# The value sum of a causal attention stage in three parts instead of four

**Profile.** How to read it: one execution, slowest core, us unless ns; L and a number is a source line. 1 busy time by engine, 2 the same in 40 slices (tenths; PEclk the granted TensorE clock), 3 DMA queues, 4 the chain that set the end, 5 groups by cost and what they waited for, 6 DMA issues and landing times. The chain is left out here.

```text
span 3189.3 us, 31118 instructions
## 1 busy us (share of the span) xinstructions
PE 2886.8 (91%) x11737; PEld 1931.0 (61%) x11737; DVE 1776.9 (56%) x2931; ACT 884.8 (28%) x1527; POOL 665.4 (21%) x408
## 2 busy tenths in 40 slices
PE   5999888978689989999987999969999979999968
PEld 1444444547456567667776999957788854444456
DVE  6643019999576586656622555545865423554353
ACT  1111012100344332444424565533321210001022
POOL 0000000004021113334322333323422212321222
PEclk9999999989889999999998999989999989999989
DMA  2113100010100042237643223224211132100043
GB/s 75 73 69 129 40 21 33 33 47 1 53 1 1 1 170 100 93 116 280 209 150 129 66 64 87 57 86 158 80 53 47 60 153 78 56 27 30 27 165 99
DMA packets 103898, 256.65 MB, mean 80 GB/s; under 512 B 17728, under 2 KB 33768, under 8 KB 99465
## 3 DMA queue, kind: packets, MB, share of 16 engines
q1 hardware_dynamic: 103754, 254.72, 24.0%
HBM read 196.91 MB, written 57.78 MB: 80 GB/s over the span
## 5 line engine op out<-in xcount | busy, mean ns | idle before, releaser
L310 PE MATMUL psum<-part,part 128*128 128x512 f32 (+1 forms) x1984 | 774.9, 391 | 74.6 <-DVE part L2565 24.7
L311 PE MATMUL psum<-part,part 128*128 128x512 f32 (+1 forms) x1984 | 738.5, 372 | 0.0
L312 PE MATMUL psum<-part,part 128*128 128x512 f32 (+1 forms) x1984 | 737.2, 372 | 0.0
L1530 POOL TENSOR_TENSOR part<-arena,part 128x1024 fp32r<-128x1024 f32 (+2 forms) x155 | 354.6, 2288 | 868.9 <-ACT part L1524 868.8
L310 PEld LDWEIGHTS psum<-part,part 128*128 128x128 f32 x1984 | 375.8, 189 | 162.5 <-POOL part L1530 58.3
L311 PEld LDWEIGHTS psum<-part,part 128*128 128x128 f32 x1984 | 376.6, 190 | 78.2 <-issue 12.2
L312 PEld LDWEIGHTS psum<-part,part 128*128 128x128 f32 x1984 | 375.8, 189 | 70.0
L218 PE MATMUL psum<-arena 128*128 128x512 f32 (+1 forms) x672 | 232.5, 506 | 14.4 <-DMA arena<-in_w_f 9.7
L2679 PE MATMUL psum<-arena 128*128 128x512 f32 x448 | 202.9, 616 | 32.5 <-DMA arena<-in_dft_fwd 17.2
L1524 ACT ACTIVATE part<-arena 128x1024 fp32r<-128x1024 f32 (+2 forms) x155 | 149.7, 966 | 268.5 <-PE psum L312 201.9
L2271 DVE TENSOR_REDUCE arena<-psum 128x1 f32<-128x1280 f32 x64 | 95.4, 1491 | 204.6 <-PE psum L2222 204.6
(11 more groups left out here) (284 smaller groups left out, 3952.1 us busy)
## 6 DMA issues: line engine op xcount, KB each, us to landing
arena<-in_ada_w SPq DMA_DIRECT2D x24, 1024.0 KB, 6.2
arena<-in_w_hy SPq DMA_DIRECT2D x40, 512.0 KB, 3.5
scratch_spec<-arena SPq DMA_DIRECT2D x68, 256.0 KB, 2.0
arena<-scratch_spec SPq DMA_DIRECT2D x12, 1024.0 KB, 5.4
arena<-in_w_out SPq DMA_DIRECT2D x16, 512.0 KB, 3.3
arena<-in_w_mgate SPq DMA_DIRECT2D x16, 512.0 KB, 4.1
arena<-in_w_mout SPq DMA_DIRECT2D x16, 512.0 KB, 3.2
arena<-in_w_hout SPq DMA_DIRECT2D x16, 512.0 KB, 3.5
```

The lines of the kernel that those rows point to most:

```text
L310: nc.tensor.matmul(acc, a_hi, b_hi, start=start, stop=False)
L311: nc.tensor.matmul(acc, a_hi, b_lo, start=False, stop=False)
L312: return nc.tensor.matmul(acc, a_lo, b_hi, start=False, stop=stop)
L1530: self.K.nc.gpsimd.tensor_tensor(self.lo[s][:, 0:n], self.raw[s][:, 0:n], self.hi[s][:, 0:n].bitcast(F32), ALU.subtract).then_inc(self.spl ...
```

**Starting point.**

| | before |
|---|---|
| median of 3 runs (lowest to highest) | 3191.04 us (3190.93 to 3192.62) |
| profiled execution: its own time | 3191.04 us |
| its span in the trace | 3189.3 us |
| mean granted TensorE clock | 0.959 |
| TensorE matmul busy | 2886.8 us (91%) |
| VectorE busy | 1776.9 us (56%) |
| ScalarE busy | 884.8 us (28%) |
| GpSimd busy | 665.4 us (21%) |
| value products L1262 (rows of a group of instructions) | x176, 88.5 us |
| their first and last start | 895.1 and 1118.8 us |

**Computes.**

```python
def block(bi):                      # 8 blocks of 128 queries
    ...
    s_idx = jnp.where(causal[None], s_idx, -jnp.inf)
    _, sel = lax.top_k(s_idx, k_top)
    ...
    lg_s = jnp.einsum('bqhc,bqkc->bqhk', ql, c_sel).astype(jnp.float32) * scale
    ...
    p = jax.nn.softmax(jnp.concatenate([lg_m, lg_s], axis=-1), axis=-1).astype(c.dtype)
    return (jnp.einsum('bqhm,bmc->bqhc', p[..., :N_META], c_m)
            + jnp.einsum('bqhk,bqkc->bqhc', p[..., N_META:], c_sel))
...
return jnp.einsum('bthc,hcd->bthd', o_lat, w_uv).reshape(B, E, ATTN_WIDTH)
```

**Patch.** The value sum of a group is cut in three parts instead of four. The parts lie in iterations u+2 to u+4, and the product of ones follows in iteration u+4. Iteration u+5 has no part. Where ScalarE copies (u+5), VectorE scales (u+5) and TensorE projects (u+6) is as before. The tiles of a group by part, for b+2 tiles: in blocks 0 to 7 before 0,1,0,1; 0,1,1,1; 1,1,1,1; 1,1,1,2; 1,2,1,2; 1,2,2,2; 2,2,2,2; 2,2,2,3, and after 0,1,1; 1,1,1; 1,1,2; 1,2,2; 2,2,2; 2,2,3; 2,3,3; 3,3,3.

```diff
-                for part in range(4):
+                for part in range(3):
 
                     u = i - 2 - part
                     if not last_of_group(u):
@@ -1257,11 +1257,11 @@
                                 wait_chunk(pe, q)
                         if g:
                             pe.wait_ge(scaled, g)
-                    for n in range(part * len(tiles) // 4, (part + 1) * len(tiles) // 4):
+                    for n in range(part * len(tiles) // 3, (part + 1) * len(tiles) // 3):
                         t = tiles[n]
                         last = nc.tensor.matmul(K.bank(6), values(u, t), probsT[g % 2][0:t[1], t[0], :],
                                                 start=(n == 0), stop=(n == len(tiles) - 1))
-                    if part == 3:
+                    if part == 2:
                         last.then_inc(summed, 1)
                         pe.wait_ge(diag_ready, u + 1)
                         if g and project:
```

**Outcome.** Change in run time: +0.58%.

| | before | three parts |
|---|---|---|
| median (lowest to highest) | 3191.83 us (3190.93 to 3193.34) | 3209.75 us (3205.77 to 3214.91) |
| ratio, 95% interval | 1 | 1.0058 (1.0046 to 1.007) |
| profiled execution: its own time | 3191.04 us | 3207.92 us |
| its span | 3189.3 us | 3206.1 us |
| mean granted clock | 0.959 | 0.958 |

The kernel became 17.9 us slower, by the medians. TensorE's and VectorE's busy times rose by 3.0 and 1.7 us only, so this is waiting. The attention stage shows all of it: from the first scores to the last projection it takes 238.1 us before (884.14 to 1122.28) and 254.6 us after (882.81 to 1137.45), +16.5 us of the +16.8 us between the two spans. (Its value products begin only at 895.1 us before.)

A forecast was written before the change was run, and what follows sets the result against it. The prediction took TensorE to bound the attention stage from four key blocks on, VectorE the small blocks. Its terms, +7 (blocks 4 to 7), +1 (block 3) and -2 us (blocks 0 and 1), gave +6 us: 3197 us, range 3190 to 3201 us.

The forecast's parts named there:

- Pause A in blocks 4 to 7: Iterations without value tiles: TensorE idles near 0.9 us for the maximum in each of eight units, +7 us.
- The spread product, its copy and the scaling come one iteration earlier: End of each group: worth nothing in late blocks, but takes most of VectorE's wait back in small blocks.
- The small blocks: Blocks 0 and 1, bound by VectorE: perhaps 0.5 us kept in each of four groups, -2 us.
- +1 us in block 3: Block 3, nearly as full as later ones: packed iterations grow, two times 0.5 us.
- The 6.7 us in 12 waits for the maximum: TensorE's waits before the change, taken to show that the small blocks are bound by VectorE.
- The 0.92 us ahead of the copy: Block 2: the copy was put 0.92 us behind TensorE, with VectorE's 0.76 us wait on the path.
- The forecast's way to a faster kernel: VectorE's waits cost some 1 us in ten groups, late TensorE idling only 0.5 us: about 3185 us; faster had chance 0.06.

The follow-up runs named there:

- two parts: The changed kernel with two parts instead of three (u+2 and u+3, product of ones in u+3), so two iterations of each group hold no part; 3223.28 us.

**Why the prediction was wrong.**

The change was forecast to cost 6 us (3197 us, range 3190 to 3201 us), with no difference a little likelier than slower. It cost 17.9 us, or 0.6% (3209.75 us against 3191.83 us), and the time is 8.75 us above the range.

**Main cause.** From block 3 on the attention stage is bound by TensorE, which before the change had no pause there until the last scores were made: busy in 80.00 of 80 us before, 75.02 of 80 us after, at full clock in both. Packing the value tiles into three iterations leaves a fourth in which TensorE has only transposes between two sets of scores. It is then idle twice a group: for VectorE's maximum of the unit (A), and, having got ahead, for the scaling of the finished sum, which still holds the bank that the next sum needs (B). In the eight such iterations of blocks 4 to 7 a group takes 1.1 to 1.9 us longer, 12.5 us in all. With A filled (the spread product put back into the empty iteration, 3195.71 us) 5.6 us of these remained; with B taken away (the sum scaled first in that iteration, 3199.92 us) 7.2 us. The two add up to 12.8 us.

**Pause A in blocks 4 to 7: right.** The forecast was that with no value tiles behind the transposes TensorE would wait about 0.9 us for the maximum in each of eight iterations, 7 us. With B taken away it was 0.78 to 1.02 us a group, 7.2 us in all, and with two parts a second such iteration cost 0.86 us. The pauses that the trace records there are smaller, 0.57 to 0.75 us; the distance between two like events of neighbouring groups is the better measure. One input was a guess: the scores were put some 0.4 us behind the start of the maximum, and in block 7 they followed it by 0.26 us (1103.87 and 1104.13).

**"The spread product, its copy and the scaling come one iteration earlier": the step that failed.** The forecast moved all three and put nothing in its sum for a TensorE that gets ahead of the scaling. Only the product on TensorE moved. ScalarE's copy and VectorE's scaling stayed in iteration u+5, as the diff shows, and there the copy stands behind the exponential and a copy of transposes: the exponential began at 957.89, the copy at 959.10, the scaling at 959.72, and TensorE was idle 0.80 us for it. This pause B was worth 5.6 us in blocks 4 to 7, and 8.8 us of the stage came back when the scaling alone was moved ahead. The Trainium skill, "PSUM — Partial Sum Buffer", section "Engine vs sequencer instructions", says that the queues of ScalarE and VectorE are strictly first in, first out and that matmuls complete in program order. The traces agree: neither the copy, 0.59 us, nor the value product slipped past what stood ahead of it.

**The small blocks: wrong sign.** Blocks 0 and 1 were taken to be bound by VectorE, so that its wait for the copy (0.76 us in block 2) would in part be won back, -2 us there and, for fuller packed iterations, +1 us in block 3. Measured from the first scores of the stage, the first scaling came 0.6 us later, and from there to the scaling of group 5 it took 5.1 us longer. Of these 5.8 us one half lies in groups 0 to 3 and one half in the two groups scaled in block 3. VectorE's wait for the copy did fall, from 33.5 to 18.1 us, and its wait for scores rose from 37.8 to 66.0 us. Two rows were misread. The 6.7 us in 12 waits for the maximum are waits of weight loads, and they lie between 925.1 and 1007.8 us, in blocks 2 to 5, while no product waited for L1464 (in blocks 0 and 1 the maximum is L1465, and products waited 1.3 us for it in three waits). The 0.92 us ahead of the copy are ScalarE's idle time until the spread product arrived. The kernel before shows no pause of TensorE between 932.59 and 1104 us: that, and not a wait of VectorE, tells which engine binds. From group 0 to group 5 the single variants left +0.8 us (A filled) and +1.6 us (B gone), together less than half of the +5.1 us of the change. Why the pauses reinforce one another there was not settled. The forecast's way to a faster kernel, VectorE's waits on the path in full in blocks 0 to 4, fell with this term.

**The end of the stage.** The last group but one took 1.7 us less after the change, which the forecast did not have; no run tested why. The stage adds up to 5.8 us (groups 0 to 5) + 12.5 us (6 to 13) - 1.7 us, the 16.5 us by which it is longer; the sum of +6 us had +7 us for pause A, nothing for B and -1 us for the early groups.

**Another explanation, "packing overloads the other iterations": fell.** With the same three parts one iteration later, so that the projection covers the maximum in the empty iteration and the sum is scaled in good time, the kernel took 3190.77 us, ratio 0.9995 (0.9985 to 1.0004) to the kernel before, and each group from 6 to 13 its old time within 0.02 us.

**What to carry to other kernels.**

In a software pipeline, work of the binding engine that depends on nothing in the same step (here the value tiles, 0.86 us each) is what hides the reply of the other engines, so keep some of it in every step, or leave empty only a step that holds other such work. When a producer is moved earlier, look up where its consumers stand in their own engines' queues: if they don't move too, the buffer is freed no sooner. The Trainium skill, "Perfetto Trace Analysis", section "Optimization Strategy", advises to look for the gaps of the busiest engine within the stretch of interest and for the semaphore behind each; here that gives both causes, L1464 and L1310, at once, where the busy shares (91% before, 90% after) show next to nothing.

**What the runs showed of the hardware.**

A pause of TensorE is recorded shorter than it costs: 0.57 to 0.75 us before the scores of blocks 4 to 7, where the group became 0.78 to 1.02 us longer with that pause alone. The end of a matmul in the trace is modelled, and the last of a row is shown longer (1.18 us for nine transposes, behind which value products start after 1.01 us, at 1081.08, when there are any). That is 0.17 us of a mean difference of about 0.25 us (5.3 us recorded against 7.2 us in eight groups); the rest is open.

With two parts TensorE's granted clock fell before the last group. TensorE had waited 2.50 us, made transposes for 1.17 us and waited 1.88 us, and the eight value product instructions behind that took 6.60 us at a granted clock of 0.50, against 4.65 us for ten at 1.00. With three parts the one wait of 1.88 us at the same place left the clock at 1.00, and six such instructions took 2.81 us.
